# A mixture-of-experts gather by rows of split operands, with an earlier branch and products by halves

**Profiler page.** How to read it: one execution, slowest core, us unless ns; L and a number is a source line. 1 busy time by engine, 2 the same in 40 slices (tenths; PEclk the granted TensorE clock), 3 DMA queues, 4 the chain that set the end, 5 groups by cost and what they waited for, 6 DMA issues and landing times.

```text
span 1007.7 us, 14254 instructions
## 1 busy us (share of the span) xinstructions
PE 902.2 (90%) x5936; PEld 517.9 (51%) x5936; DVE 375.9 (37%) x985; ACT 213.2 (21%) x468; POOL 0.5 (0%) x5
## 2 busy tenths in 40 slices
PE   2599868997999999999959995889889999999994
PEld 0388634554555544555327883445455553555531
DVE  0376283634422232222233818364351232212323
ACT  1331325413111101111031133342221101111012
POOL 0000000000000000000000000000000000000000
PEclk9899978999999999999969998799979999999998
DMA  9998538934299999999993656660419999999971
GB/s 337 390 369 254 188 147 303 386 147 167 112 375 386 428 388 385 384 392 423 367 369 105 200 180 231 227 275 0 167 41 375 419 396 385 384 388 427 385 307 64
DMA packets 63102, 293.54 MB, mean 291 GB/s; under 512 B 2484, under 2 KB 12852, under 8 KB 50744
## 3 DMA queue, kind: packets, MB, share of 16 engines
q1 hardware_dynamic: 62880, 292.01, 73.4%
q10 hardware_dynamic: 152, 0.54, 0.2%
HBM read 291.49 MB, written 1.05 MB: 290 GB/s over the span
## 4 chain that ended last, share of the span: by engine, by line
PE 83%; DVE 8%; ACT 3%; DMA 2%; issue 2%; SPq 1%; DVEq 0%; ACTq 0%
PE bank L562 22%; PE bank L531 12%; PE bank L371 11%; PE bank L584 11%; PE bank L775 6%; PE bank L417 4%; PE bank L599 3%; DMA ring<-ada_w_in 2%; PE bank L518 2%; PE bank L381 2%; PE bank L492 1%; PE bank L720 1%; PE bank L507 1%; PE bank L446 1%; PE bank L573 1%
## 5 line engine op out<-in xcount | busy, mean ns | idle before, releaser
L562 PE MATMUL bank<-ring,arena 128*32 128x512 f32 x2048 | 226.0, 593 | 0.0
L562 PEld LDWEIGHTS bank<-ring,arena 128*32 128x32 f32 x2048 | 64.6, 110 | 143.0 <-issue 142.5
L531 PEld LDWEIGHTS bank<-sel,xn 128*128 128x128 f32 x512 | 124.2, 334 | 12.0 <-issue 11.7
L531 PE MATMUL bank<-sel,xn 128*128 128x128 f32 x512 | 128.3, 407 | 0.1
L371 PE MATMUL bank<-hT,ring 128*128 128x256 f32 x512 | 114.3, 385 | 2.7 <-ACT hT L897 2.7
L584 PE MATMUL bank<-ring,hidT 128*32 128x512 f32 x1024 | 113.2, 594 | 1.6 <-ACT hidT L925 1.6
L371 PEld LDWEIGHTS bank<-hT,ring 128*128 128x128 f32 x512 | 98.0, 193 | 20.0 <-issue 3.4
L1259 DVE SCALAR_TENSOR_TENSOR raw<-bank,wslot,grow 128x512 f32<-128x512 f32 x32 | 22.6, 748 | 156.6 <-PE bank L584 156.6
L417 PE MATMUL bank<-ring,scz 128*32 128x512 f32 x384 | 53.5, 685 | 22.6 <-DMA ring<-ada_w_in 22.6
L584 PEld LDWEIGHTS bank<-ring,hidT 128*32 128x32 f32 x1024 | 32.5, 110 | 69.8 <-issue 68.1
L1275 DVE TENSOR_TENSOR x<-bank,x 128x512 f32<-128x512 f32 x64 | 40.1, 684 | 66.6 <-PE bank L599 66.4
(11 more groups left out here) (237 smaller groups left out, 783.5 us busy)
## 6 DMA issues: line engine op xcount, KB each, us to landing
ring<-moe_w_gate_in SPq DMA_DIRECT2D x32, 2048.0 KB, 11.5
ring<-moe_w_up_in SPq DMA_DIRECT2D x32, 2048.0 KB, 11.8
ring<-moe_w_down_in SPq DMA_DIRECT2D x32, 2048.0 KB, 9.4
ring<-ada_w_in SPq DMA_DIRECT2D x24, 2048.0 KB, 14.0
ring<-w_in_in SPq DMA_DIRECT2D x8, 2048.0 KB, 17.9
ring<-w_out_in SPq DMA_DIRECT2D x4, 2048.0 KB, 13.7
ring<-cmp_k_w_in SPq DMA_DIRECT2D x2, 2048.0 KB, 14.5
ring<-cmp_v_w_in SPq DMA_DIRECT2D x2, 2048.0 KB, 8.5
```

Of the source, the lines that this page charges most:

```text
L531: last = mm(b[:, (k % 4) * P:(k % 4 + 1) * P], xn[:, t, k:D:KD], sel[:, t, :], start=(t == 0), stop=(t == TT - 1))
L562: last = mm(b[o:o + QUAD, :], xg[:, k, o:o + QUAD], w[j][:, k * CH:(k + 1) * CH], start=(k == 0), stop=(k == KD - 1))
```

**Old kernel.**

| | before |
|---|---|
| time, median of 3 | 1009.12 us |
| the profiled execution | 1009.63 us |
| its span | 1007.7 us |
| PE busy | 902.2 us (90%) |
| DVE busy | 375.9 us (37%) |
| ACT busy | 213.2 us (21%) |
| DMA | 293.54 MB, mean 291 GB/s |

**Task.**

```python
x = x + g1 * (y @ w_out[l])
h2 = _rmsnorm(x, norm2_g[l]) * (1.0 + sc2) + sh2
x = x + g2 * _hier_moe(h2, moe_rg_w[l], moe_rg_b[l], moe_re_w[l], moe_re_b[l], moe_w_gate[l],
                       moe_w_up[l], moe_w_down[l])
...
# _hier_moe: 4 groups of 4 experts; a token goes to one group and to two experts of it
for g in range(MOE_GROUPS):
    hid = jax.nn.silu(jnp.einsum('td,edf->tef', t, w_gate[g])) * jnp.einsum('td,edf->tef', t, w_up[g])
    y = y + jnp.einsum('tef,efd->td', hid * comb[:, g, :, None], w_down[g])
```

**Patch.** The normalised rows `xn` are split into a rounded part `xnh` and a rest `xnl`, both in fp32r, and `sel` is made in fp32r. The gather multiplies `sel` with the two parts and makes rows of tokens (128 x 512, two halves), which are copied to SBUF (`xgt`), transposed, and scaled and shifted into `xg` as before. The fields of the routing move to another buffer. The branch for overfull experts stands ahead of the last pass. The down products finish one half of the columns before the other begins, with a signal for each. The sums of squares for the RMS norm are taken in halves of 512 columns, each as soon as its half of `x` is written.

```diff
+        xnh = overlay("xnh", [P, TT, D], f32r)
...
+        xnl = overlay("xnl", [P, TT, D], f32r)
...
-        sel = sb("sel", [P, TT, P])
+        sel = sb("sel", [P, TT, P], f32r)
+        sel32 = sel[:, :, :].bitcast(f32)
...
+        xgt = xn[:, 0, :]
+        route = acc[:, 2, :]
...
-            def gather(l, i, half):
-
-                if half == 0:
-                    pe.wait_ge(q["sel_ready"], n("sel_ready"))
-                b = (act_job if half else dve_job)("gather", l, i, half)
-                for k in range(4 * half, 4 * half + 4):
-                    for t in range(TT):
-                        last = mm(b[:, (k % 4) * P:(k % 4 + 1) * P], xn[:, t, k:D:KD], sel[:, t, :],
-                                  start=(t == 0), stop=(t == TT - 1))
-                last.then_inc(q["act_full" if half else "dve_full"], 1)
+            def gather_rows(l, i):
+
+                pe.wait_ge(q["sel_ready"], n("sel_ready"))
+                for h in range(2):
+                    b = (dve_job if h else act_job)("rows", l, i, h)
+                    for part in (xnh, xnl):
+                        for t in range(TT):
+                            last = mm(b[:, :], sel[:, t, :], part[:, t, h * CH:(h + 1) * CH],
+                                      start=(part is xnh and t == 0), stop=(part is xnl and t == TT - 1))
+                    last.then_inc(q["dve_full" if h else "act_full"], 1)
+
+            def gather_columns(l, i):
+
+                for h in range(2):
+                    wait_drained("rows", l, i, h)
+                for half in range(2):
+                    b = (act_job if half else dve_job)("gather", l, i, half)
+                    for k in range(4):
+                        last = nc.tensor.transpose(b[:, k * P:(k + 1) * P], xgt[:, 4 * half + k:D:KD], ident)
+                    last.then_inc(q["act_full" if half else "dve_full"], 1)
 
...
-                for j in range(FH // P):
-                    for h in range(2):
+                for h in range(2):
+                    for j in range(FH // P):
                         for c in range(4):
                             o = c * QUAD
                             last = mm(opsum[h][o:o + QUAD, :], hidT[i % 2][:, j * P + o:j * P + o + QUAD],
                                       w[c][:, j * D + h * CH:j * D + (h + 1) * CH],
                                       start=(j == 0), stop=(j == FH // P - 1))
-                last.then_inc(q["down_done"], 1)
-                n("down_done")
+                    last.then_inc(q["down_done"], 1)
+                    n("down_done")
...
-                for half in range(2):
-                    gather(l, 0, half)
+                pe.wait_ge(q["xl_ready"], TT * (l + 1))
+                gather_rows(l, 0)
                 if l < L - 1:
                     mod_cols(l + 1, 1)
+                gather_columns(l, 0)
                 for i in range(NPAIR):
+                    if i == NPAIR - 1:
+                        pe.wait_ge(q["routed"], l + 1)
+                        full = pe.value_load(flag[0:1, 0:1], min_val=0, max_val=1)
+                        with pe.If(full > 0):
+                            dense_pass(l)
                     up(l, i, "g")
                     if i:
                         scatter(l, i - 1)
                     selection(l, i)
                     up(l, i, "u")
                     if i < NPAIR - 1:
-                        gather(l, i + 1, 0)
+                        gather_rows(l, i + 1)
                     transpose(l, i)
                     if i < NPAIR - 1:
-                        gather(l, i + 1, 1)
+                        gather_columns(l, i + 1)
                     down(l, i)
                 scatter(l, NPAIR - 1)
-                pe.wait_ge(q["routed"], l + 1)
-                full = pe.value_load(flag[0:1, 0:1], min_val=0, max_val=1)
-                with pe.If(full > 0):
-                    dense_pass(l)
...
-            def row_roots(tiles_apart=False):
-
-                if tiles_apart:
-                    A(stat[:, 6:7], C("eps"), ACT.Sqrt)
-                for t in range(TT):
-                    if tiles_apart:
-                        act.wait_ge(q["x_done"], n("x_done"))
-                    step(A(arena[:, t * D:(t + 1) * D], x[:, t, :], ACT.Square, accum_out=stat[:, t:t + 1]))
+            def row_roots(marks):
+
+                A(stat[:, 10:11], C("eps"), ACT.Sqrt)
+                for h, t in marks:
+                    if marks[h, t]:
+                        act.wait_ge(*sem_at(q, marks[h, t]))
+                    at = D + t * D + h * CH
+                    step(A(arena[:, at:at + CH], x[:, t, h * CH:(h + 1) * CH], ACT.Square,
+                           accum_out=stat[:, 2 * h + t:2 * h + t + 1]))
                     own()
-                    A(stat[:, 2 + t:3 + t], stat[:, t:t + 1], ACT.Sqrt, bias=C("eps"), scale=1.0 / D)\
-                        .then_inc(q["norm_root"], 1)
+                    if h == 0:
+                        A(stat[:, 4 + t:5 + t], stat[:, t:t + 1], ACT.Identity, bias=C("eps"), scale=1.0 / D)
+                    else:
+                        A(stat[:, 6 + t:7 + t], stat[:, 2 + t:3 + t], ACT.Sqrt, bias=stat[:, 4 + t:5 + t], scale=1.0 / D)\
+                            .then_inc(q["norm_root"], 1)
+
+            def scattered(l):
+
+                return {(h, t): drained["scatter", l, NPAIR - 1, t, h] for h in range(2) for t in range(TT)}
+
+            def projected():
+
+                return {(h, t): ("x_done", n("x_done")) for t in range(TT) for h in range(2)}
 
...
+            def gather_rows(l, i):
+
+                b = full()
+                A(xgt[:, 0:CH], b[:, :], ACT.Copy).then_inc(q["act_free"], 1)
+
...
+                if i < NPAIR - 1:
+                    gather_rows(l, i + 1)
                 b = full()
                 if i >= 2:
-                    act.wait_ge(q["down_done"], NPAIR * l + i - 1)
+                    act.wait_ge(q["down_done"], 2 * (NPAIR * l + i - 1))
                 A(hidT[i % 2][:, :], b[:, :], ACT.Copy).then_inc(q["act_free"], 1)
...
-                row_roots(tiles_apart=True)
+                row_roots(projected())
                 evac(grow[:, 0:CH])
                 evac(grow[:, CH:D])
+                act.wait_ge(q["xn_ready"], TT * (2 * l + 1) + 1)
+                A(xnh[:, 0, :], xn[:, 0, :], ACT.Copy).then_inc(q["xh_ready"], 1)
                 rows_to_hT(1)
+                A(xnh[:, 1, :], xn[:, 1, :], ACT.Copy).then_inc(q["xh_ready"], 1)
...
+            def gather_rows(l, i):
+
+                b = full()
+                step(V.tensor_copy(xgt[:, CH:D], b[:, :]), "dve_free")
+
...
-                vec.wait_ge(q["down_done"], NPAIR * l + i + 1)
                 for h in range(2):
+                    vec.wait_ge(q["down_done"], 2 * (NPAIR * l + i) + h + 1)
...
-            def scatter(last=False):
+            def scatter():
 
                 for h in range(2):
                     for t in range(TT):
                         b = full()
                         dst = x[:, t, h * CH:(h + 1) * CH]
                         step(V.tensor_tensor(dst, b[:, :], dst, ALU.add), "dve_free")
-                        if last and h:
-                            own("dve_free")
-                            vec.sem_inc(q["x_done"], 1)
 
...
+                for t in range(TT):
+                    wait("xh_ready")
+                    step(V.tensor_tensor(xnl[:, t, :], xn[:, t, :], xnh[:, t, :], ALU.subtract), "xl_ready")
...
+                gather_rows(l, 0)
+                if l < L - 1:
+                    mod_cols(l + 1, 1)
                 gather_columns(l, 0)
 
...
+                    if i == NPAIR - 1:
+                        more = vec.value_load(flag[0:1, 0:1], min_val=0, max_val=1)
+                        with vec.If(more > 0):
+                            dense_pass(l)
                     if i:
                         result_lo()
                         scatter()
                         select_tokens(i + 1)
                     hidden(l, i)
                     if i < NPAIR - 1:
+                        gather_rows(l, i + 1)
                         gather_columns(l, i + 1)
                     result(l, i)
                 result_lo()
-                scatter(last=True)
-                more = vec.value_load(flag[0:1, 0:1], min_val=0, max_val=1)
-                with vec.If(more > 0):
-                    dense_pass(l)
+                scatter()
 
 
```

More of the change, by code:

```diff
@@ L161, in now @@
         return self.n[name]
-DENSE_SEMS = ("steps", "begin", "turned", "hT", "up", "silu", "hid", "hidT", "down", "added", "flat")
-SEMS = ("consts", "c_in", "x_in", "late_in", "sc_ready", "bias_row", "modcols", "norm_root", "xn_ready",
+DENSE_SEMS = ("steps", "begin", "turned", "hT", "up", "silu", "hid", "hidT", "down", "flat")
+SEMS = ("consts", "c_in", "x_in", "late_in", "sc_ready", "bias_row", "modcols", "norm_root", "xn_ready", "xh_ready", "xl_ready",
```

(62 more changed lines are left out.)

**Estimate beforehand.** TensorE's products and weight traffic were taken as close limits, with weights capping a layer at 221 us instead of 248. Gains of 2 x 28 + 2 = 58 us, less about 3 for head loads, gave 954 us, range 942 to 968.

**Outcome.** The kernel now needs 4.5% less time.

The changed kernel takes 963.84 us in the median of 4 runs (962.23 to 968.72), the kernel before 1008.72 us beside it. The ratio is 0.9554 with a 95% interval of 0.9518 to 0.9590: 44.9 us faster. The profiled execution took 968.72 us and is the slowest of the four; its span is 966.8 us against 1007.7 us, its granted clock 0.935 against 0.944.

The account below looks back on a forecast made before the run.

Parts of the forecast that it names:

- TensorE's relief by the gather: Mixture stage: fp32r products and transposes replace the fp32 gather, taking 4.7 us off a 32.00 us pass, to 27.3 us.
- The cap by the weight traffic: Mixture stage: weight loads at 423 to 428 GB/s hold a layer to 221 us instead of 248, a gain of 27 us.
- the branch, put down as a gain at the end: End of the kernel: moving the branch, half squares and the down product by halves take about 2 us off.
- The boundary of the layers: Between the layers: head loads of layer two queue behind the last weights, a loss of about 3 us.
- The routing stage: Before the first pass: the shorter first gather gains 2 us a layer; split copies and subtractions lose 1 us a layer.
- The way to the other side: Mixture passes: weight waits lower TensorE's clock, passes stretch to 33 us, kernel about 1,020 us; chance of slower 0.03.

**Why the prediction was right, and where it was wrong.**

The forecast was 954 us with a range of 942 to 968 us; measured were 963.84 us. The direction and the range hold. The main cause of the gain is the gather in fp32r by rows: with the old gather put back alone into the changed kernel, it took 1003.1 us in a single execution, 39.3 us more.

**TensorE's relief by the gather: right, a little too large.** The forecast took 4.7 us off a pass, to 27.3 us. The trace shows 7.79 us of old gather replaced by 2.07 us of row products, 0.36 us of waiting for their copies and 1.13 us of transposes: 4.2 us off, and passes of 27.72 us as long as the weights are ahead. The wait was not counted, and the eight transposes had been put at 0.94 us.

**The cap by the weight traffic: right in kind and rate, short by 6 to 7 us a layer.** The forecast said that 88 MB at 423 to 428 GB/s would set a layer, 221 us instead of 248 us. The rate was 426 to 428 GB/s at a DMA share of 1.00 to 1.01. The Trainium skill, "HBM Reference", section "Specifications (TRN2)", gives about 425 GB/s for a core that streams alone, bounded by its DMA engines; this trace agrees with 427 GB/s. With half of each expert's tile loaded the kernel took 945.2 us, 18.7 us less, and TensorE's waits in the later passes went away. But the loads took longer than 207 us. In the changed kernel the first is issued at 270.5 us and the last lands at about 482.0 us (issued at 463.2, 18.8 us to landing), 211.5 us for 88.08 MB, 416 GB/s on average: in the first pass a slot comes free less often than the queues could fill it, and the window from 265 to 300 us shows a share of 0.82. With nothing else in the way (the branch left out) the last down product of layer one, after its wait, took 8.75 us and not 7, and the layer's mixture 7.3 us to the first load, 211.5 us for the loads and 8.8 us behind them, 227.6 us in all.

**The step that failed: the branch, put down as a gain at the end.** The forecast counted moving the branch, the half squares and the split down product as 2 us off the end. The end did give 2.9 us (14.9 to 12.0), 1.4 of them by the branch, as with it put back the end took 13.4 us. But the branch's new place lies where TensorE has work: it stopped 4.75 us in layer one and 4.56 us in layer two, and the gate product behind the stop took 9.17 and 8.77 us instead of 7.07. With the branch left out the kernel took 952.4 us: the branch costs 11.4 us. The cause is the jump over the dense pass: with the flag read but no branch it took 951.8 us, with the branch over a body of one expert instead of 16 it took 954.8 us. The branch instruction on TensorE's sequencer takes 6.35 and 6.29 us over the long body and 0.37 and 0.22 us over the short one. In each long one lies one packet of 16 KB of an instruction queue (464.7 to 465.7 us in layer one), and TensorE starts again 1.7 us after it. So what TensorE waits for are instructions from behind the jump. That this queue serves TensorE is inferred from these times, as no view names its engine. The packet takes 0.9 to 1.45 us everywhere; what differs is its start, 3.9 and 3.8 us after the branch begins at about 422 GB/s of traffic, and 1.5 and 1.0 us after it with half of each expert's tile loaded, when 56 and 36 GB/s were under way. Why it starts later is not shown; that it queues behind weights is the likely reading. The Trainium skill, "Runtime: NRT & Kernel Launch", section "Instruction fetch mechanics", says that a taken branch to a target outside the engine's loaded pages forces a fetch by DMA before execution goes on; by that rule the stop depends on whether the target is loaded, and so on the body's length, and these runs agree with it.

**The boundary of the layers: wrong in sign.** The forecast charged 3 us for head loads of layer two that queue behind the last weights. Instead, from the last down product to the end of the next output projection the time fell from 210.7 to 203.9 us. The old branch behind the scatter had stopped TensorE there for 1.72 us, with the rows ready, and for 3.30 us amid its transposes. With the branch put back there alone, the kernel took 965.8 us, with 209.9 us for this stretch and stops of 2.04 and 4.20 us; the mixtures were 227.6 and 226.5 us, as without the branch. The move thus traded about 9 us at the boundary and the end for about 12 us in the mixtures by these traces, and by the medians (965.8 and 963.8 us) nothing that can be measured. No loss by queued head loads can be seen.

**The routing stage: about right.** The forecast was 2 us a layer gained by the first gather and 1 us lost by the split. From the output projection to the first gate product the trace has 1.7 us less in layer one and 3.0 us less in layer two; against the changed kernel with the old gather it is 1.3 and 1.2 us less, and that is the share of gather and split. In layer one the split costs nothing: 14.6 us before and 14.7 us after from the projection to the first gather.

**The way to the other side: seen, but small.** The forecast named a falling clock that stretches the passes to 33 us as the way to a slower kernel. The granted clock did fall behind stops, to 0.77 over the eighth gate product of layer one and 0.81 in layer two, and single products took 8.7 to 9.2 us instead of 7.07. It cost about 2 us at each such place. Without the branch the longest pass took 30.4 us; with it the step from the seventh to the eighth gate product of layer one took 34.4 us, of which 4.75 us are the stop.

Together: 952.4 us is what the kernel takes without the branch, close to the forecast of 954 us, and that is partly luck, since misses of both signs cancel in it: the two mixtures gave 12 us less than forecast, and the boundary (8.3 us gained where 3 were charged), the routing and the end gave about 15 us more. The distance of the measured time from 952.4 us is the branch.

**What to carry to other kernels.**

When a stage has two limits close together, work out both before sizing a gain: 4.2 us a pass off TensorE gave less than that in the later passes, because the weights' rate of 427 GB/s took over. A branch that is never taken is not free when it jumps over a long unrolled body: a body one sixteenth as long took 9.0 of its 11.4 us away. Moving it did not help here: also behind the last scatter, where TensorE waits for rows anyway, it cost as much. In the trace, look at the branch instruction's own duration, at the packets of the instruction queues, and for a second stop some products later. Whether a body written as a loop keeps the short one's time was not tried.

**What the runs showed of the hardware.**

A branch instruction on TensorE over a dense pass of 16 unrolled experts took 6.2 to 6.4 us in the four cases in which the DMA queues carried 385 to 422 GB/s, and 3.6 to 4.3 us in the six in which they carried 36 to 195 GB/s. Over a body 16 times shorter it took 0.37 and 0.22 us. In the changed kernel 4.75 and 4.56 us of it stood as a stop (1.3 us of the latter beside a wait for weights), 2.33 and 1.79 us with half of each expert's tile loaded, and 2.25 and 1.96 us with the old gather. Behind the jump over the short body TensorE stopped for 1.29 and 1.46 us. Waiting for and reading the flag by itself left no gap.

In each long branch one packet of 16 KB of a queue marked "instruction" runs for 0.9 to 1.45 us. A second stop can come after the jump, amid independent transposes: 1.51 us of work, then 4.20 us of nothing, with a second such packet in it.
